# Channel mixer with hi and lo activations streamed together: five matmuls for six, layer loop unrolled

## The diff under test

The outer layer loops become Python loops, and the third ada round of the last layer and its last weight pair are left out. In the channel mixer, apart from the first quad of a layer and the down product of the third group, hi and lo activations of a chunk lie side by side as 1152 columns. The hi weights pass over all of them in three matmuls (320, 512 and 320 columns) and the lo weights over the first 576 in two (320 and 256), into three PSUM banks, columns 192 of the first to 320 of the third. The tile then holds two parts of 576 columns in PSUM that have to be added: ScalarE copies one, VectorE adds the other, or the residual is applied twice.

```diff
-        NH = sb("norm_hi", [P, KX, 2, HALF], F32R)
-        NL = sb("norm_lo", [P, KX, 2, HALF], F32R)
-        MH = sb("mid_hi", [P, 8, 2, HALF], F32R)
-        ML = sb("mid_lo", [P, 8, 2, HALF], F32R)
+        NX = sb("norm_hi_lo", [P, KX, 2, 2, HALF], F32R)
+        MX = sb("mid_hi_lo", [P, 8, 2, 2, HALF], F32R)
+        NH, NL, MH, ML = NX[:, :, 0], NX[:, :, 1], MX[:, :, 0], MX[:, :, 1]
...
-        XTMP = sb("x_tmp", [P, 2, NST_])
+        XTMP = sb("x_tmp", [P, 4, NST_])
...
+        VV = [wk(6)[:, 0:TOK], wk(9)[:, 0:TOK]]
...
-        B_R, B_I, B_MISC, B_ADA = 4, 5, 6, 7
+        BANKS = ((0, 1), (3, 4), (2, 5), (6, 7))
+        B_R, B_I, B_MISC, B_ADA = 2, 5, 6, 7
+        WIDE0 = 192
...
-            return PS[:, 2 * s:2 * s + 2, 0:HALF]
+            first, second = BANKS[s]
+            return PS[:, first:second + 1:second - first, 0:HALF]
+
+        def wide(s, part):
+
+            cols = PS[:, 3 * s:3 * s + 3, :].rearrange("p b n -> p (b n)")
+            return cols[:, WIDE0 + part * TOK:WIDE0 + (part + 1) * TOK]
+
+        def wide_halves(s, part):
+            return wide(s, part).rearrange("p (h n) -> p h n", h=2)
...
+        def ada_rounds(l):
+            return ((l, 1), (l, 2), (l + 1, 0))[:3 if l < L - 1 else 2]
...
-            with sp.Fori(0, L) as l:
-                load(l * PL + 1, 1, a["w_in"][bass.ds(l, 1), :, 256:512])
+            for l in range(L):
+                load(l * PL + 1, 1, a["w_in"][l:l + 1, :, 256:512])
...
-                after = l * -1 + (L - 1)
-                load(l * PL + n, 0, a["w_in"][bass.ds(after, 1), :, 0:256])
-
-            sp.wait_ge(lo_done, L * PL + 3)
+                if l < L - 1:
+                    load(l * PL + n, 0, a["w_in"][l + 1:l + 2, :, 0:256])
+
+            sp.wait_ge(lo_done, L * PL + 2)
...
+                for i, (lr, r) in enumerate(ada_rounds(l)):
...
+            def wide_tile(pair, i, xs, order, ready=None):
+
+                r, c, b = i // 2, (i % 2) * P, 3 * (i % 2)
+                if i % 2 == 0:
+                    pe.wait_ge(lo_done, pair + (i // 2 + 3))
+                pe.wait_ge(psum_free[i % 2], pair + (i // 2 + 1))
+                for j, k in enumerate(order):
+                    if ready is not None:
+                        pe.wait_ge(ready[0], ready[1] + (j + 1))
+                    hi, lo = WH[:, r, k, c:c + P], WL[:, r, k, c:c + P]
+                    x = xs[:, k].rearrange("p x h n -> p (x h n)")
+                    start, stop = j == 0, j == len(order) - 1
+                    T.matmul(PS[:, b, WIDE0:512], hi, x[:, 0:320], start=start, stop=False)
+                    T.matmul(PS[:, b + 1, :], hi, x[:, 320:832], start=start, stop=False)
+                    T.matmul(PS[:, b + 2, 0:320], hi, x[:, 832:1152], start=start, stop=stop)
+                    T.matmul(PS[:, b, WIDE0:512], lo, x[:, 0:320], start=False, stop=stop)
+                    last = T.matmul(PS[:, b + 1, 0:256], lo, x[:, 320:576], start=False, stop=stop)
+                last.then_inc(tile_done, 1)
...
-                    if k == 0:
-                        pe.wait_ge(ada_rows_ready, l * 3 + (i + 1))
-                    ada_slice(l * 24 + (8 + 8 * i + k), k)
+                    if i < len(ada_rounds(l)):
+                        if k == 0:
+                            pe.wait_ge(ada_rows_ready, l * 3 + (i + 1))
+                        ada_slice(l * 24 + (8 + 8 * i + k), k)
...
-                            tile(l * PL + q * 2 + T_UP[g] // 2, i, NH, NL, range(KX))
-                    if g == 0:
+                            wide_tile(l * PL + q * 2 + T_UP[g] // 2, i, NX, range(KX))
+                    if g == 0 and l < L - 1:
                         ada_turn(l * 3 + 4)
                     with pe.Fori(0, 2 if g < 2 else 1) as q:
                         for i in range(4):
-                            tile(l * PL + q * 2 + T_DN[g] // 2, i, MH, ML, range(K),
-                                 (mid_ready, l * 30 + made) if i == 0 else None)
+                            mids = (mid_ready, l * 30 + made) if i == 0 else None
+                            if g < 2:
+                                wide_tile(l * PL + q * 2 + T_DN[g] // 2, i, MX, range(K), mids)
+                            else:
+                                tile(l * PL + q * 2 + T_DN[g] // 2, i, MH, ML, range(K), mids)
...
-                        A(pp(CIN[e]), pr(slot(e)), ACT.Copy)
-                        A(sp4(CIN[e]), sm(slot(e)), ACT.Copy).then_inc(psum_free[e], 1)
+                        if v_slot:
+                            A(pp(CIN[e]), pr(slot(e)), ACT.Copy)
+                            A(sp4(CIN[e]), sm(slot(e)), ACT.Copy).then_inc(psum_free[e], 1)
+                        else:
+                            A(pp(CIN[e]), pr(wide_halves(e, 0)), ACT.Copy)
+                            A(sp4(CIN[e]), sm(wide_halves(e, 0)), ACT.Copy).then_inc(u_half, 1)
                     split(l, T_UP[g] // 2 + 2, q)
                     for e in range(2):
                         act.wait_ge(conv_out, l * KF + q * 2 + (made + e + 1))
                         A(GE[e][:, PADS:], UC[e][:, PADS:], ACT.Gelu_apprx_tanh).then_inc(gelu_out, 1)
+                    if not v_slot:
+                        for e in range(2):
+                            act.wait_ge(tile_done, l * TL + q * 4 + (T_UP[g] + 2 + e + 5))
+                            A(VV[e], wide(e, 0), ACT.Copy).then_inc(v_half, 1)
                     for e in range(2):
 
-                        act.wait_ge(psum_free[e], l * PL + q * 2 + (T_UP[g] // 2 + 3))
+                        if v_slot:
+                            act.wait_ge(psum_free[e], l * PL + q * 2 + (T_UP[g] // 2 + 3))
+                        else:
+                            act.wait_ge(v_prod, l * KF + q * 2 + (made + e + 1))
...
+            def wide_residual(wait, s, xm, mod, free):
+
+                dve.wait_ge(tile_done, wait)
+                hi, lo = wide_halves(s, 0), wide_halves(s, 1)
+                tmp = [XTMP[:, 2 * s + i].rearrange("p (h b t) -> p h b t", h=2, t=TS) for i in range(2)]
+                step(V.scalar_tensor_tensor(out=pr(xm), in0=pr(hi), scalar=mod(0, 1), in1=pr(xm),
+                                            op0=ALU.mult, op1=ALU.add))
+                V.tensor_tensor(tmp[0], sm(hi), perseq(mod(1, NJ)), ALU.mult)
+                V.tensor_tensor(tmp[1], sm(lo), perseq(mod(1, NJ)), ALU.mult)
+                V.scalar_tensor_tensor(out=pr(xm), in0=pr(lo), scalar=mod(0, 1), in1=pr(xm),
+                                       op0=ALU.mult, op1=ALU.add).then_inc(psum_free[s], 1)
+                dve.wait_ge(psum_free[s], free)
+                for part in tmp:
+                    step(V.tensor_tensor(sm(xm), sm(xm), part, ALU.add))
...
+                dve.sem_inc(u_half, 2)
+                dve.sem_inc(v_half, 2)
+                dve.sem_inc(v_prod, 2)
...
+                        if not v_slot:
+                            dve.wait_ge(u_half, l * KF + q * 2 + (made + e + 1))
+                            V.tensor_tensor(pp(row), pp(row), pr(wide_halves(e, 1)), ALU.add)
+                            V.tensor_tensor(sp4(row), sp4(row), sm(wide_halves(e, 1)), ALU.add).then_inc(psum_free[e], 1)
                         dve.wait_ge(psum_free[e], l * PL + q * 2 + (T_UP[g] // 2 + 2))
...
-                        dve.wait_ge(tile_done, l * TL + q * 4 + (T_UP[g] + 2 + e + 5))
-                        dve.wait_ge(gelu_out, l * KF + q * 2 + (made + e + 1))
-                        product(HID[e], pp(GE[e]), sp4(GE[e]), slot(v_slot + e), psum_free[e])
+                        if v_slot:
+                            dve.wait_ge(tile_done, l * TL + q * 4 + (T_UP[g] + 2 + e + 5))
+                            dve.wait_ge(gelu_out, l * KF + q * 2 + (made + e + 1))
+                            product(HID[e], pp(GE[e]), sp4(GE[e]), slot(v_slot + e), psum_free[e])
+                        else:
+                            dve.wait_ge(v_half, l * KF + q * 2 + (made + e + 1))
+                            V.tensor_tensor(VV[e], VV[e], wide(e, 1), ALU.add).then_inc(psum_free[e], 1)
+                            dve.wait_ge(psum_free[e], l * PL + q * 2 + (T_UP[g] // 2 + 3))
+                            dve.wait_ge(gelu_out, l * KF + q * 2 + (made + e + 1))
+                            product(HID[e], pp(GE[e]), sp4(GE[e]), halves(VV[e]), v_prod)
...
-                                residual(l * TL + q * 4 + (T_DN[g] + e + 5), e % 2,
+                                wide_residual(l * TL + q * 4 + (T_DN[g] + e + 5), e % 2,
```

More of the change, by code:

```diff
@@ L195, in hybrid_trunk_kernel @@
         t1_ready, rs_copied, ns_read = sem("t1_ready"), sem("rs_copied"), sem("ns_read")
+        u_half, v_half, v_prod = sem("u_half"), sem("v_half"), sem("v_prod")
         NVEC = 16
         block = ctx.enter_context(nc.Block())
+        def ada_rounds(l):
+            return ((l, 1), (l, 2), (l + 1, 0))[:3 if l < L - 1 else 2]
         def done(l, t):
@@ L258, in _ @@
                     for s in range(2):
```

(68 more changed lines are left out.)

## The program it belongs to

```python
def layer(x, c, ...):
    mod = (silu(c) @ w_ada + b_ada)[:, None, :]
    sh1, sc1, g1, sh2, sc2, g2 = jnp.split(mod, 6, axis=-1)
    hn = rmsnorm(x, norm1_g) * (1.0 + sc1) + sh1
    proj = hn @ w_in                                   # 1024 -> 2560
    ...                                                # RG-LRU heads and short-conv heads
    x = x + g1 * (jnp.concatenate([lru_out, sc_out], axis=-1) @ w_out)
    hn2 = rmsnorm(x, norm2_g) * (1.0 + sc2) + sh2
    u, v = jnp.split(hn2 @ ffn_w_up, 2, axis=-1)       # 1024 -> 2 x 2816
    uc, new_fc = causal_conv(u, st_fc, ffn_conv_w)     # width 3
    x = x + g2 * ((jax.nn.gelu(uc) * v) @ ffn_w_down)
    return x, ...                                      # and the new states
```

## The kernel as it stood

| what | value |
| --- | --- |
| time, median of 3 | 1389.32 us |
| profiled execution, span | 1388.3 us |
| PE busy, DVE busy, ACT busy | 1337.3 us (96%), 704.9 us (51%), 470.1 us (34%) |
| chain that ended last | PE 92%, DVE 3%, DMA 2%, issue 1%, ACT 1% |
| PEclk in 40 slices | 7899999999999999999989999998999999999999 |
| DVE product work<-work,ps (L788), mean of one | 687 ns |
| DVE mid_lo, norm_lo subtraction (L784), mean | 758 ns |
| ACT copy to mid_hi (L718), mean | 685 ns |
| ACT copy of u from PSUM (L709), mean | 600 ns |
| DVE lo split of a weight pair (L774), ACT hi split (L547) | 2290 ns, 1910 ns |

### Its profile

How to read it: one execution, slowest core, us unless ns; L and a number is a source line. 1 busy time by engine, 2 the same in 40 slices (tenths; PEclk the granted TensorE clock), 3 DMA queues, 4 the chain that set the end, 5 groups by cost and what they waited for, 6 DMA issues and landing times.

```text
span 1388.3 us, 24750 instructions
## 1 busy us (share of the span) xinstructions
PE 1337.3 (96%) x9795; PEld 1265.5 (91%) x9795; DVE 704.9 (51%) x1218; ACT 470.1 (34%) x591; POOL 52.0 (4%) x102
## 2 busy tenths in 40 slices
PE   5799999999999999999979999998999999999998
PEld 3698888799999999999969888888999999999997
DVE  2763663475533544355566168337554345434556
ACT  3523653252312332123343256226322223222332
POOL 2000000000000000000020000000000000000001
PEclk7899999999999999999989999998999999999999
DMA  9545655512222212221242655661222122122113
GB/s 318 174 152 170 208 199 182 182 61 92 80 71 92 91 60 91 91 73 64 79 136 89 209 178 184 208 222 38 92 91 91 61 91 91 61 91 91 64 62 119
DMA packets 110869, 166.60 MB, mean 120 GB/s; under 512 B 3688, under 2 KB 101961, under 8 KB 103622
## 3 DMA queue, kind: packets, MB, share of 16 engines
q1 hardware_dynamic: 102309, 113.61, 24.7%
q0 software_dynamic: 8320, 51.86, 11.1%
q10 hardware_dynamic: 160, 0.05, 0.0%
HBM read 162.51 MB, written 2.99 MB: 119 GB/s over the span
## 4 chain that ended last, share of the span: by engine, by line
PE 92%; DVE 3%; DMA 2%; issue 1%; ACT 1%; SPq 0%; DVEq 0%; POOLq 0%; ACTq 0%
PE ps L345 29%; PE ps L347 28%; PE ps L346 28%; PE ps L404 4%; DMA ada_w<-in_w_ada 1%; PE ps L490 1%; PE ps L427 1%; DMA work<-in_x_prompt 1%; DVE work L811 1%; DMA work<-in_w_ada 0%; DVE w_raw L1166 0%; PE ps L368 0%; PE ps L419 0%; DVE work L833 0%; PE ps L370 0%
## 5 line engine op out<-in xcount | busy, mean ns | idle before, releaser
L345 PE MATMUL ps<-norm_hi,w_hi 128*128 128x288 f32 x2048 | 612.7, 299 | 14.6 <-DVE norm_lo L784 13.8
L346 PE MATMUL ps<-norm_lo,w_hi 128*128 128x288 f32 x2048 | 606.7, 296 | 0.0
L347 PE MATMUL ps<-norm_hi,w_lo 128*128 128x288 f32 x2048 | 604.5, 295 | 0.0
L345 PEld LDWEIGHTS ps<-norm_hi,w_hi 128*128 128x128 f32 x2048 | 386.6, 189 | 34.4 <-issue 33.5
L347 PEld LDWEIGHTS ps<-norm_hi,w_lo 128*128 128x128 f32 x2048 | 388.0, 189 | 0.0
L346 PEld LDWEIGHTS ps<-norm_lo,w_hi 128*128 128x128 f32 x2048 | 387.3, 189 | 0.0
L345 PE MATMUL ps<-mid_hi,w_hi 128*128 128x288 f32 x904 | 269.3, 298 | 0.0
L346 PE MATMUL ps<-mid_lo,w_hi 128*128 128x288 f32 x904 | 266.7, 295 | 0.0
L347 PE MATMUL ps<-mid_hi,w_lo 128*128 128x288 f32 x904 | 265.8, 294 | 0.0
L774 DVE TENSOR_TENSOR w_lo<-w_raw,w_hi 128x2048 fp32r<-128x2048 f32 x93 | 213.0, 2290 | 94.8 <-ACT w_hi L547 94.6
L547 ACT ACTIVATE w_hi<-w_raw 128x2048 fp32r<-128x2048 f32 x93 | 177.7, 1910 | 165.2 <-PE ps L347 164.5
(11 more groups left out here) (189 smaller groups left out, 867.2 us busy)
## 6 DMA issues: line engine op xcount, KB each, us to landing
ada_w<-in_w_ada POOLq DMA_DIRECT2D x48, 1024.0 KB, 5.2
w_raw<-in_ffn_w_up SPq DMA_DIRECT2D x44, 1024.0 KB, 5.1
w_raw<-in_w_in SPq DMA_DIRECT2D x21, 1024.0 KB, 5.2
w_raw<-in_ffn_w_down SPq DMA_DIRECT2D x16, 1024.0 KB, 5.0
w_raw<-in_w_out SPq DMA_DIRECT2D x8, 1024.0 KB, 4.9
w_raw<-in_ffn_w_down SPq DMA_DIRECT2D x8, 768.0 KB, 4.2
work<-in_w_ada SPq DMA_DIRECT2D x4, 1024.0 KB, 11.3
work<-in_x_prompt SPq DMA_DIRECT2D x4, 512.0 KB, 5.3
```

Source lines behind the costliest of these rows:

```text
L345: T.matmul(out, WH[:, r, k, c:c + P], xh[:, k, h, :], start=start, stop=False)
L346: T.matmul(out, WH[:, r, k, c:c + P], xl[:, k, h, :], start=False, stop=False)
L347: last = T.matmul(out, WL[:, r, k, c:c + P], xh[:, k, h, :], start=False, stop=stop)
```

## A guess before measuring

The prediction took TensorE to bound the kernel where the change acts. Its terms summed as 1389 - 48 (stream) - 10 (ada round) + 5 (waits) = 1336 us; it predicted 1337 us, range 1327 to 1371.

## Measured

Faster: a run takes 1.3% less time than it did.

The changed kernel takes 1372.82 us (median of 4 runs, 1370.58 to 1374.39) for 1389.29 us before on the same chips (4 runs): ratio 0.9871, 95% interval 0.985 to 0.9892, 16.5 us less. That is faster, as forecast, but by a third of the 52 us that were forecast, and the time is just above the stated range of 1327 to 1371 us.

The account below looks back on a forecast made before the run.

Parts of the forecast that it names:

- The five-matmul stream: Channel mixer of both layers: five matmuls for six save 53 ns on each of 896 weight blocks, -48 us.
- a floor of 133 ns for each matmul with its weight load: Channel mixer: a matmul with its weight load takes at least about 133 ns, so a block costs 747 ns for 800.
- the dropped ada round: Layer 1 loses its third ada round: eight slices of 1.18 us, -9 us, and about 1 us with its copy.
- the gaps where down follows up: Channel mixer, start of down products: PE waits for the last mid rows, 4 x 0.3 + 2 x 1.8 = +5 us.
- room on VectorE and ScalarE: Channel mixer: added copies and adds, near 0.7 us each, fit within a tile of 6 us.
- the case in which every tile is held up: Longer ScalarE and VectorE chain holds psum banks about 2 us on each of 112 tiles: 1560 us; slower had chance 0.03.
- The alternative that the forecast named: Each matmul costs its columns plus 13 ns; a block saves 13 ns, 12 us in all: 1372 us; no own chance given.

## Afterwards

### Why the prediction was wrong

**The main cause.** The change is 16.5 us faster because the layer loop is unrolled and because layer 1 no longer computes what nobody uses. With the loop unrolled and nothing else changed the kernel took 1383.93 us for 1390.43 (ratio 0.995, 95% interval 0.9933 to 0.9966); with the unused third ada round and last weight pair of layer 1 dropped as well, still with six matmuls for a block, 1371.86 us (0.9874, 0.9854 to 0.9893). The full change has 0.9871. The five-matmul stream, to which the forecast gave 48 us, is worth between nothing and 3 us: 0.0003 of the ratio with the work dropped and 0.0014 (2.9 us between the medians) with it in place, both inside the intervals.

**Wrong: a floor of 133 ns for each matmul with its weight load.** The forecast saw matmuls of 288 columns start every 133 ns where 2.4 GHz would need 120, and every 240 ns at 1.2 GHz with nothing on top, and took the difference for a floor set by the weight load. It then priced 320 and 256 columns at 133 and 512 at 213, a block of 747 ns. Measured were 148, 118 and 231 ns, and 793.3 ns for the block. The 288 columns were never at a floor: the stream itself takes 0.46 ns a column at the high clock (118/256, 133/288, 148/320; 0.45 at 512), where 2.4 GHz would be 0.417. Five matmuls for six with the same 1728 columns save nothing but the slightly cheaper 512, 6.7 ns for 53, so over the 896 blocks 6 us for 48. The error was to explain the distance behind one length by a floor. The 240 ns at the low clock fit a floor and a rate alike, and every product of that stage has 288 columns, but the same stage of the kernel before has four small transpositions of 128 columns, each with weights of its own. Matmuls and weight loads there (start, us):

```profile
1053.62 0.60 PE L412 MATMUL ps<-ident,ada_rows 128*128 128x128 f32 x4
1053.98 0.38 PE L345 MATMUL ps<-mid_hi,w_hi 128*128 128x288 f32 x1
1054.19 0.30 PE L346 MATMUL ps<-mid_lo,w_hi 128*128 128x288 f32 x1
1053.49 0.49 PEld L412 LDWEIGHTS ps<-ident,ada_rows 128*128 128x128 f32 x4
1053.95 0.19 PEld L345 LDWEIGHTS ps<-mid_hi,w_hi 128*128 128x128 f32 x1
```

The granted clock is 1.00 in this stretch. From the first of the four to the start behind them it is 0.36 us, and the start after that comes 0.08 us later than its like, so the four cost 0.44 us, 110 ns each. The five loads start 0.115 us apart in the mean. A floor of 133 ns would make the four 0.53 us. A transposition is not a product, but these rows of the trace before already spoke against 133 ns as the floor that a weight load sets.

**The floor exists, but lower.** A short matmul with its weight load costs about 112 ns, however few its columns. With a block cut into 512, 512, 128, 512 and 64 columns the kernel took 1483.5 us, and the two short matmuls cost 112.4 and 112.5 ns; with two of 160 columns in place of one of 320 it took 1437.6 us, 112.5 ns for each (one run of either). At 0.46 ns a column that is 245 columns, so 288 columns are already above it and there was nothing for longer matmuls to win.

**Missed: the turn of the layer loop.** The forecast gave the unrolling no term. In the kernel before, VectorE stopped 710.2 us into the kernel with the other engines idle already; ScalarE began again 3.0 us later and TensorE 3.8 us later, and 14.96 us lay between the last matmul of layer 0 and the first of layer 1; with the unrolling alone it is 9.24 us, and 8.84 us in the full change. The sign was in the profile before, in the waits of TensorE (us in total, times, longest), the largest that no other engine and no transfer ends:

```profile
PE ps L427 <- issue: 5.0, 1, 5.0
```

**Right: the dropped ada round.** The forecast put the third round of layer 1, eight slices of 1.18 us and a copy, at 10 us. Putting that round back, together with the last weight pair, cost 9 us with the wide stream, and 10.6 us (0.9874 against 0.9950) without; 8.0 us of the 9 lie in the mixing sub-layer, where the slices are.

**Right in size, in part by luck: the gaps where down follows up.** Forecast were 5 us, from 1.8 us where a group has 6 blocks and 0.3 us where it has 8. Measured, with the late start of the matmul behind each gap (0.1 us), they are 1.9 us twice and 0.35 us at three places of the four, 4.9 us. For the groups of 6 two errors cancel: their down product keeps six matmuls for a block, so its last block was due 4.0 us behind the last up tile and not 3.7, and the chain of copies, product and subtraction took 5.8 us and not 5.5. The forecast put the gaps down to the length of that chain; most of them come from its order, ScalarE copying the second v tile before it rounds the first. With that order turned round the kernel took 1368.36 us (0.9838, 0.9818 to 0.9857). Against the 1371.86 us of the kernel without the wide stream on the same chip, the stream is then worth 3.5 us by the medians and 5 us by the ratios.

**Right: room on VectorE and ScalarE.** VectorE has 46 to 48 us more work in each channel mixer (209.7 us before, 255.3 and 258.1 after), and apart from these gaps TensorE has no wait there that the kernel before didn't have. So the case in which every tile is held up and the time is 1560 us did not come about.

The terms as measured: 1389.3 - 6 (blocks) - 9.8 (ada round and last pair, between the 9 and 10.6 us above) - 6.5 (unrolling) + 4.9 (gaps) = 1371.9 us, for 1372.8. The alternative that the forecast named, a saving of 13 ns for each matmul and 1372 us, has nearly the right time for the wrong reason: it too gave the wide stream 12 us where the blocks gave 6, and the unrolling none.

### What to carry to other kernels

Before matmuls are merged, find two lengths of the moving operand (the columns that stream through TensorE) in a trace at the same clock: if the spacing grows in proportion (here 118, 133, 148 ns for 256, 288, 320 columns), the columns are the price and merging saves nothing; here it could pay only for matmuls below about 245 columns, whose stream is shorter than the 112 ns of a matmul with its load. When a change bundles several things, price each, the dull ones too: "issue" time at the edge of a hardware loop and work of the last pass that nobody reads were worth 16 us here, without touching the inner stage. And when two tiles pass in turn through two engines, try to finish the first before starting the second where something waits for both: that order alone gave 4.5 us here.

### What the runs showed of the hardware

- The high clock does not double the stream. 288 float32r columns took 240 ns at 1.2 GHz (granted clock 0.50) and 133.3 ns at 2.4 GHz (granted clock 1.00), a factor of 1.80. The Trainium skill, page "TensorE: Matmul & The Clock Gate", section "Back-to-back issue gap", has for the gap of N columns N/1.2 ns at the low clock, with which the trace agrees, and N/2.4 + 2.5 ns at the high one, which gives an estimate of 122.5 ns for 288 columns. The trace has 133.3 ns, and the measurement decides. What takes the other 11 ns no run here shows.
- A short matmul with a 128 x 128 weight load costs about 112 ns (112.4 and 112.5 ns behind 128 and 64 columns, 112.5 behind 160). The cost of the load is hidden behind a longer matmul, and behind a short one it shows on the matmul after it. The same page of the Trainium skill, section "LDWEIGHTS (loading the stationary operand)", has P/1.2 ns for P columns, which gives an estimate of 107 ns for a load. The trace agrees: where the matmuls are short, the closest loads start 0.11 us apart.
- The return of the hardware loop over a whole layer put 3.8 us of "issue" on the chain, 3.0 of them with no compute engine at work. The instruction queues moved 7 packets between 705 and 722 us, 4 of them in the standstill, for 2 in the unrolled kernel. The page "Runtime: NRT & Kernel Launch", section "Instruction fetch mechanics", of the Trainium skill says that a taken branch whose target is outside the resident window must wait for its instructions to be fetched. The packets and the standstill agree with it, though no run here shows what each engine waited for. The short inner loops of the channel mixer show no such gap: TensorE is busy for 425.10 of 425.32 us there.
